# A one-core diffusion layer with expert retrieval: short blocks, the sparse tiles' end, and attention rows turned ahead

## The chip, the cores and the metric

The kernel runs on one core of a Trainium2 chip. The time is the device time of one execution in microseconds. The kernel before took 3622.6 us, the median of 3 runs (3621.92 to 3624.04).

The engines are named TensorE (PE in the profile; its weight loads are PEld), VectorE (DVE), ScalarE (ACT), GpSimd (POOL) and SyncE (SP). SyncE computes nothing here and issues DMAs; ScalarE and GpSimd issue some too.

## The reference, cut to what matters

One layer works on 9 tiles of 128 tokens: tile 0 is the prompt, tiles 1 to 8 are the latent tokens. Attention and retention give 512 columns each of a mix, an output projection follows, and then each token retrieves experts:

```python
x = x + g1 * (jnp.concatenate([att, ret], axis=-1) @ p['w_out'])
h2 = modulate(x, p['norm2_w'], sh2, sc2)
x = x + g2 * peer(h2, p['w_pq'], p['sub_keys1'], p['sub_keys2'], p['u_table'], p['v_table'])
...
# peer, per block of tokens xb
top_s, sel = lax.top_k(cand, PEER_TOPK)
eidx = jnp.take_along_axis(cidx, sel, axis=-1)
g = jax.nn.softmax(top_s, axis=-1).astype(xb.dtype)
act = jax.nn.gelu(jnp.einsum('thkd,td->thk', u_table[eidx], xb), approximate=False)
return jnp.einsum('thk,thkd->td', g * act, v_table[eidx])
```

There are 16384 experts, 8 heads with 16 experts each, so 128 picks per token, and u and v have 1024 columns. All data are float32.

## The kernel before, in words

The program is a row of stages with a barrier between them: modulation, projection (`stage_project`), query, key and value, attention, retention (`stage_retention`), scores (`stage_scores`) and experts (`stage_experts`). Inside a stage each engine has its own program, and semaphores order them.

**Projection.** The input projection goes by chunks of 320 columns over the 9 tiles. Beside it the table u is turned into rows: SyncE loads pieces of 512 KB, VectorE turns them, and ScalarE issues the store (`store_rows`, L573). In `late_chunk` (L589) ScalarE evicts tile t of a chunk and then stores turned piece t - 1, for t from 1 to 8. Four pieces are in the ring.

**Retention.** It begins with a chain of seven steps (`order`, L1317) that carries the backward state through the chunks: GpSimd scales the keys, TensorE multiplies into `bank_s` (L1413), VectorE updates the state (L1534). After the third step the first tile's queries and keys are turned. Then come the nine tiles: TensorE multiplies keys by queries into `bank_a` (L1445), VectorE masks them (L1567), TensorE multiplies by the values into `bank_o`, VectorE normalises and writes columns 512 to 1023 of `keep.mix` (L1619). Columns 0 to 511 hold attention's rows since the stage before.

**Scores.** For each tile GpSimd copies the row of the mix to `mx` (`mix_rows`, L1779), TensorE turns it by eight 128x128 transposes (`transpose_mix`, L1837), ScalarE copies the columns to `mT` (`mix_columns`, L1929), TensorE projects by `w_out` (L1845). VectorE gates (`gated_rows`, L2024), GpSimd adds the residual (L1786), ScalarE normalises, TensorE turns and multiplies by the keys (L1859), ScalarE keeps the scores (L1961), and VectorE takes the sixteen best twice and writes the pairs. The tiles go through this in turns (`in_turns`, L1739), several in flight. When the last tiles are being sorted, TensorE makes six *down products* ahead (`down_late`, L1906): u of one block of 128 experts by the normalised rows of the last three tiles, of which ScalarE takes the GELU and stores it to `act_dram`.

**Experts.** Tiles 0 to 2 are *sparse*: for each of the 128 picks (a *rank*) GpSimd gathers one row per token by an indirect DMA into one of two slots per tile (`gather`, L2524), first of u, which VectorE multiplies and sums (`dots`, L2647), and in the second half of v, which VectorE adds with its weight (`sums`, L2662). Tiles 3 to 8 are *dense*, in two groups of three tiles. A group goes through 128 blocks of 128 experts: the down product (24 matmuls, L2767, L2768, L2771), GELU (L2481), a product with the dense weights (`weigh`, L2633), and the *up product* of 18 matmuls (L2785). To keep float32's precision in a faster format, u, v, the rows and the weighted activations g are each split in a rounded part (hi, ScalarE) and a remainder (lo, VectorE).

`blocks` (L2318) gives each engine its order: in turn j TensorE does down j + 2 and up j + 1. ScalarE rounds u of j + 2, then g of j + 1 (`gelu_rounded`, L2487), then v of j + 2 (`split_v`, L2474). VectorE makes the u remainder, weighs j + 1, and then does `rest` (L2678): the ranks that fall due in this block, the g remainder (L2640) behind the first of a rank's three operations, and last the v remainder of j + 2 (L2622). How many ranks are due after block j of group g is the formula `ranks_after` (L2304), which counts a long block as three and a short one as one.

A block is *short* if its down product was made ahead. The last 22 blocks of the second group are (`AHEAD` = 6 + 16): six down products are made in the last sort and sixteen at the start of the experts' stage. In short blocks v goes through four places, since u's buffers are free, and SyncE loads v and the kept activation (192 KB) of a block when the weighing of three blocks before is done.

**The end.** SyncE loads x1 of the sparse tiles into u's and v's buffers when the last v remainder is done. VectorE multiplies the three sums by the gate (L2714) and adds x1 (L2717), then takes the three dense tiles, one product with the gate (`finished`, L2669) and one addition (`added`, L2675) each. SyncE stores the six tiles in that order.

## Time and profile before

| | |
|---|---|
| runs (median of 3) | 3622.6 us |
| profiled execution | 3620.35 us, of which the span is 3618.6 us |
| granted TensorE clock, mean | 0.978 of full speed |
| TensorE busy | 3438.1 us (95%) |
| VectorE busy | 2979.7 us (82%) |
| ScalarE busy | 1384.9 us (38%) |
| GpSimd busy | 1471.6 us (41%) |
| DMA | 1047.11 MB, 289 GB/s over the span |

Projection runs from about 110 to 400 us of the span, attention up to 738, retention from 740 to 828, scores from 836 to 1332, experts from there to the end. The first dense group begins near 1496 and the second near 2360. Times in the rows below are microseconds from the start of the span; a row's number after "x" is the count of like instructions merged in it. The time of a row of the timeline is that of its merged instructions together. "<-" names what ended an idle time.

### The profile page before, as it was taken

How to read it: one execution, taken by the hardware profiler on the slowest of the kernel's cores; microseconds unless marked ns; L12 is line 12 of the kernel's file. 1: busy time of each engine (PE TensorE's matmuls, PEld its weight loads, DVE VectorE, ACT ScalarE, POOL GpSimd, SP SyncE). 2: the span in 40 equal slices, each digit the busy share in tenths (PEclk: the TensorE clock that was granted, in tenths of full speed). 3: DMA queues.
4: the chain of work that ended last, by engine and by line, in shares of the span. 5: the costliest groups of instructions: out<-in, count | busy, mean ns of one | idle time of the engine just before them, and what ended most of it. 6: DMA issues, size and time to landing. Idle time of an engine off the chain costs nothing.

```text
span 3618.6 us, 55150 instructions
## 1 busy us (share of the span) xinstructions
PE 3438.1 (95%) x18166; PEld 2870.6 (79%) x18166; DVE 2979.7 (82%) x5751; ACT 1384.9 (38%) x2085; POOL 1471.6 (41%) x1110
## 2 busy tenths in 40 slices
PE   7899889987999969999999999999999999999998
PEld 2899769876444436789888988899888999999986
DVE  8455678864788899799999999988888989988887
ACT  7411454442122228444444444433333333333332
POOL 3222120052322210264444444454466776655651
PEclk9999999989999979999999999999999999999999
DMA  8699429855411128899999999999999999999996
GB/s 307 212 351 351 158 95 321 299 204 197 142 35 35 64 84 324 320 349 355 342 359 350 337 355 352 345 364 361 308 358 380 371 361 371 362 373 355 373 355 239
DMA packets 399089, 1047.11 MB, mean 289 GB/s; under 512 B 32042, under 2 KB 184974, under 8 KB 389618
## 3 DMA queue, kind: packets, MB, share of 16 engines
q0 software_dynamic: 133984, 504.42, 38.8%
q1 hardware_dynamic: 217212, 483.93, 36.7%
q10 hardware_dynamic: 47768, 57.31, 4.6%
q8 instruction: 52, 0.85, 0.1%
q14 instruction: 73, 0.60, 0.0%
HBM read 892.13 MB, written 153.40 MB: 289 GB/s over the span
## 4 chain that ended last, share of the span: by engine, by line
PE 55%; DMA 4%; DVE 2%; POOL 1%; issue 1%; ACT 0%; SPq 0%; ACTq 0%; DVEq 0%
PE p_y L2785 26%; PE p_a L2768 9%; PE p_a L2767 8%; PE p_a L2771 8%; PE pw L2202 2%; PE p_y L2742 1%; DMA weights_spill<-wt 1%; DMA rows<-in_v,pairsT 1%; POOL rows L2531 1%; DVE rows L2647 1%; DMA rows<-u_rows,pairsT 0%; PE p_a L2202 0%; DMA v_raw<-in_v 0%; DVE v_lo L2622 0%; DMA act_ahead<-pairsT 0%
## 5 line engine op out<-in xcount | busy, mean ns | idle before, releaser
L2531 POOL DMA_INDIRECT rows<-u_rows,pairsT x384 | 488.9, 1273 | 584.1 <-DVE pairsT L2647 534.3
L2531 POOL DMA_INDIRECT rows<-in_v,pairsT x384 | 587.0, 1529 | 341.0 <-DVE h_rows L2662 253.9
L2767 PE MATMUL p_a<-h_hi,u_hi 128*128 128x384 f32 x1872 | 629.1, 336 | 6.1 <-ACT pairsT L2481 5.2
L2768 PE MATMUL p_a<-h_lo,u_hi 128*128 128x384 f32 x1872 | 632.1, 338 | 0.0
L2662 DVE SCALAR_TENSOR_TENSOR h_rows<-rows,pairsT,h_rows 128x1024 f32<-128x1024 f32 x381 | 477.1, 1280 | 56.0 <-DMA rows<-in_v,pairsT 52.2
L2647 DVE CUSTOM_DVE_ANT_0 rows<-rows,h_rows 128x1024 f32<-128x1024 f32 x384 | 459.3, 1220 | 20.8 <-DMA rows<-u_rows,pairsT 20.4
L2785 PE MATMUL p_y<-v_hi,g_hi 128*128 128x512 f32 x1476 | 468.0, 398 | 1.2 <-ACT g_hi L2487 1.2
L2785 PE MATMUL p_y<-v_lo,g_hi 128*128 128x512 f32 x1476 | 458.0, 391 | 0.0
L2785 PE MATMUL p_y<-v_hi,g_lo 128*128 128x512 f32 x1476 | 376.7, 390 | 4.4 <-DVE g_lo L2640 4.4
L2771 PE MATMUL p_a<-h_hi,u_lo 128*128 128x384 f32 x1872 | 364.3, 335 | 5.5 <-DVE u_lo L2606 5.5
L2767 PEld LDWEIGHTS p_a<-h_hi,u_hi 128*128 128x128 f32 x1872 | 352.7, 188 | 16.7 <-issue 6.5
L2487 ACT ACTIVATE g_hi<-pairsT 128x384 fp32r<-128x384 f32 x256 | 134.7, 526 | 588.4 <-DVE pairsT L2633 580.8
L2768 PEld LDWEIGHTS p_a<-h_lo,u_hi 128*128 128x128 f32 x1872 | 352.6, 188 | 9.0
L2474 ACT ACTIVATE v_hi<-v_raw 128x1024 fp32r<-128x1024 f32 x246 | 259.3, 1054 | 232.6 <-PE p_y L2785 228.6
L2606 DVE TENSOR_TENSOR u_lo<-u_raw,u_hi 128x1024 fp32r<-128x1024 f32 x234 | 285.5, 1221 | 63.9 <-ACT u_hi L2460 63.0
L2771 PEld LDWEIGHTS p_a<-h_hi,u_lo 128*128 128x128 f32 x1872 | 328.8, 188 | 6.6 <-DVE u_lo L2606 6.6
L2785 PEld LDWEIGHTS p_y<-v_hi,g_lo 128*128 128x128 f32 x1476 | 277.6, 188 | 62.9 <-DVE g_lo L2640 5.2
L2785 PEld LDWEIGHTS p_y<-v_lo,g_hi 128*128 128x128 f32 x1476 | 277.1, 188 | 62.9
L2622 DVE TENSOR_TENSOR v_lo<-v_raw,v_hi 128x1024 fp32r<-128x1024 f32 x246 | 300.4, 1221 | 14.0 <-ACT v_hi L2474 10.6
L2785 PEld LDWEIGHTS p_y<-v_hi,g_hi 128*128 128x128 f32 x1476 | 268.0, 188 | 45.0 <-ACT g_hi L2487 1.8
L1859 PE MATMUL psc<-wc,hs 128*128 128x512 f32 x576 | 251.2, 595 | 0.0
L2210 ACT ACTIVATE wt<-pw 128x512 f32 (+1 forms) x144 | 157.1, 1091 | 238.6 <-PE pw L2202 197.8
(378 smaller groups left out, 5998.6 us busy)
## 6 DMA issues: line engine op xcount, KB each, us to landing
v_raw<-in_v SPq DMA_DIRECT2D x246, 512.0 KB
u_raw<-in_uT SPq DMA_DIRECT2D x234, 512.0 KB
w_ring<-weights_spill POOLq DMA_DIRECT2D x31, 1536.0 KB
wada<-in_w_ada SPq DMA_DIRECT2D x48, 512.0 KB, 7.0
u_rows<-pairsT ACTq DMA_DIRECT2D x48, 512.0 KB, 6.7
key_cols<-in_uT SPq DMA_DIRECT2D x48, 512.0 KB, 7.2
u_rows<-key_rows SPq DMA_DIRECT2D x48, 512.0 KB, 5.6
weights_spill<-wt SPq DMA_DIRECT2D x24, 1024.0 KB, 5.0
```

The source lines that it names most:

```text
L1859: last = nc.tensor.matmul(psc[:, 4 * b:4 * b + 4, :], hs[:, k, :], wc[:, k, 4 * b:4 * b + 4, :], start=k == 0, stop=k == KD - 1)
L2210: self.nc.scalar.activation(out.rearrange("p j b -> p b j"), banks[s % len(banks)], ACT.Copy, scale=1.0 / SHARE_UNIT).then_inc(self.pw_rea ...
L2474: nc.scalar.activation(hi, raw, ACT.Copy).then_inc(vhi_full, 1)
L2531: pool.indirect_dma_start(rows[s][n % SLOTS][:], None, (keep.u_rows, v_rows)[g], at).then_inc(rows_in[s][n % SLOTS], 16)
L2606: nc.vector.tensor_sub(u_lo[s][:], u_raw[s][:], u_hi[s][:].bitcast(F32)).then_inc(ulo_full, 1)
L2622: nc.vector.tensor_sub(lo, raw, hi.bitcast(F32)).then_inc(vlo_full, 1)
L2647: nc.vector.tensor_tensor_reduce(out=slot[:], in0=slot[:], in1=keep.h_rows[:, s, :], op0=ALU.mult, op1=ALU.add, scale=1.0, scalar=0.0, acc ...
L2662: nc.vector.scalar_tensor_tensor(out=total, in0=slot[:], scalar=share, in1=total, op0=ALU.mult, op1=ALU.add).then_inc(rows_used, 1)
L2767: nc.tensor.matmul(p_a[:, 0:GT], u_hi[s][:, k, :], h_hi[:, k, :], start=k == 0, stop=False)
L2768: nc.tensor.matmul(p_a[:, 0:GT], u_hi[s][:, k, :], h_lo[:, k, :], start=False, stop=False)
L2771: last = nc.tensor.matmul(p_a[:, 0:GT], u_lo[s][:, k, :], h_hi[:, k, :], start=False, stop=k == KD - 1)
L2785: last = nc.tensor.matmul(p_y[i][:, half, :], part[s][:, i * P:(i + 1) * P], vv[:, half * 512:(half + 1) * 512], start=begin, stop=stop)
```

## The change

- `AHEAD_SORTED` is 8 instead of 6, so the last 24 blocks of the second group are short. Five of the eight down products stand before the second-last pairs and three behind.
- In short blocks from the third on (`early_v`) ScalarE rounds v of j + 2 before it rounds g of j + 1, and VectorE makes the v remainder and the g remainder first and the due ranks after them. `ranks_after` gives one rank less from two blocks before the first short block to three blocks into them.
- The sparse tiles end elsewhere. GpSimd loads x1 into gather slot 0 of each sparse tile when the last rank but one is used, and adds the gated sums to it. VectorE multiplies by the gate in the last turns: two tiles inside `rest`, the third after the last block.
- In retention TensorE turns the attention half of a tile's mix (four transposes) in each step of the backward chain, three tiles in the last step, and ScalarE copies the columns back in place. The two banks of `bank_o` are used. In scores, four of eight columns come from there by a copy of GpSimd, which waits for the projection before; TensorE turns only the other four.
- In projection, ScalarE stores turned piece t behind the eviction of tile t, not of tile t + 1.

```diff
-AHEAD_SORTED = 6
+AHEAD_SORTED = 8
...
-                    if 1 <= t <= EARLY_PIECES:
-                        store_rows(c, t - 1)
+                    if t < EARLY_PIECES:
+                        store_rows(c, t)
...
+    mixed_in = lambda n: ([*range(STEPS - 1)] + [STEPS - 1, STEPS, STEPS + 1])[n:n + (1 if n < STEPS - 1 else 3)]
...
                 last.then_inc(sb_upd, 1)
+                for t in mixed_in(n):
+                    turn_mixed(t)
+
+            def turn_mixed(t):
+                wait_count(pe, mixed_kept, t - 1)
+                for h in range(HEADS):
+                    last = nc.tensor.transpose(bank_o[t % 2][:, h, :], keep.mix[:, t, h * P:(h + 1) * P], keep.ident)
+                last.then_inc(mixed_turned, 1)
...
+                if prompt:
+                    pe.wait_ge(mixed_kept, TILES)
...
-            order(nothing, copies, turn)
+            def keep_mixed(n):
+                for t in mixed_in(n):
+                    act.wait_ge(mixed_turned, t + 1)
+                    nc.scalar.activation(keep.mix[:, t, 0:HV], bank_o[t % 2][:].rearrange("p h c -> p (h c)"), ACT.Copy).then_inc(mixed_kept, 1)
+
+            order(keep_mixed, copies, turn)
...
-                nc.gpsimd.tensor_copy(mx[:], keep.mix[:, t, :]).then_inc(mx_full, 1)
+                nc.gpsimd.tensor_copy(mx[:], keep.mix[:, t, D // 2:D]).then_inc(mx_full, 1)
+
+            def copy_columns(t):
+                wait_count(pool, po_full, t)
+                nc.gpsimd.tensor_copy(mT[:, 0:KH, :].rearrange("p k c -> p (k c)"), keep.mix[:, t, 0:D // 2]).then_inc(mT_copied, 1)
...
-                for k in range(KD):
-                    last = nc.tensor.transpose(pT[:, k, :], rows[:, k * P:(k + 1) * P], keep.ident)
+                for k in range(KH):
+                    last = nc.tensor.transpose(pT[:, KH + k, :], rows[:, k * P:(k + 1) * P], keep.ident)
...
-                nc.scalar.activation(mT[:], pT[:], ACT.Copy).then_inc(mT_full, 1)
+                nc.scalar.activation(mT[:, KH:KD, :], pT[:, KH:KD, :], ACT.Copy).then_inc(mT_full, 1)
...
+    x1_sparse = [rows[s][0][:] for s in range(SPARSE)]
...
+    def early_v(n):
+        return ahead(n) and n >= AHEAD_AT + 2
...
-        return min(J, -(-J * passed // total) + (j >= 4) + (j >= 8))
+        turning = g == GROUPS - 1 and whole - 2 <= j < whole + 4
+        return min(J, -(-J * passed // total) + (j >= 4) + (j >= 8) - turning)
...
             def split(n, j, s):
+                if early_v(n):
+                    rounded_v(n, s)
                 if ahead(n):
                     return
...
             def split_v(n, j, s):
+                if not early_v(n):
+                    rounded_v(n, s)
...
+            for s in range(SPARSE):
+                pool.wait_ge(rows_used, (2 * J - 2) * SPARSE + s + 1)
+                pool.dma_start(x1_sparse[s], keep.x1_dram[s]).then_inc(xs_in[s], 16)
+            for s in range(SPARSE):
+                pool.wait_ge(xs_in[s], 16)
+                pool.wait_ge(sparse_mul, s + 1)
+                nc.gpsimd.tensor_add(x1_sparse[s], x1_sparse[s], keep.h_rows[:, s, :]).then_inc(sparse_full, 1)
...
                     behind = (g * J + j + 1, 1 - j % 2)
+                    if early_v(g * J + j + 2):
+                        split_v(g * J + j + 2, j % 2)
+                        remainder(*behind)
+                        for n in range(ranks_after(g, j - 1), ranks_after(g, j)):
+                            (dots, sums)[g](n)
+                        if j >= J - 4:
+                            sparse_gated(j - J + 4)
+                        return
...
-            dve.wait_ge(xs_in, 16 * SPARSE)
-            dve.wait_ge(rows_used, 2 * J * SPARSE)
-            for s in range(SPARSE):
-                nc.vector.tensor_mul(keep.h_rows[:, s, :], keep.h_rows[:, s, :], gate[:, 0 if s == 0 else 1, :]).then_inc(sparse_mul, 1)
-            for s in range(SPARSE):
-                dve.wait_ge(sparse_mul, s + 1)
-                nc.vector.tensor_add(x1_sparse[s], x1_sparse[s], keep.h_rows[:, s, :]).then_inc(sparse_full, 1)
+            sparse_gated(SPARSE - 1)
```

## Rows read from the trace of the kernel before

**Rows 1.** Table by stretches: us, busy of each engine, PEclk, DMA share, GB/s
```profile
2750.00:3490.00 740.00, 740.00 (x3743) 673.70 (x3742) 658.04 (x661) 267.61 (x356) 481.10 (x318) 1.00 0.99 367
...
3500.00:3560.00 60.00, 52.39 (x221) 41.97 (x220) 46.62 (x54) 19.02 (x25) 28.46 (x18) 0.97 0.97 349
```

**Rows 2.** Chain of waits in order of time: start us, us, what
```profile
3013.83 4.12 PE p_y L2785 x18
...
3022.14 4.12 PE p_y L2785 x18
...
3501.91 13.60 DMA rows<-in_v,pairsT
...
3519.03 5.79 PE p_y L2785 x18
...
3534.38 11.06 DMA v_raw<-in_v
...
3554.53 37.03 PE p_y L2785 x162
```

**Rows 3.** Timeline of TensorE at the end: start us, us, instruction
```profile
3494.07 1.55 PE L2771 MATMUL p_a<-h_hi,u_lo 128*128 128x384 f32 x8
...
3603.17 0.61 PE L2785 MATMUL p_y<-v_hi,g_lo 128*128 128x512 f32 x2
```

**Rows 4.** TensorE's waits, 3470 to 3620: us, times, longest us
```profile
PE p_y L2785 <- ACT g_hi L2487: 6.4, 3, 4.2
```

**Rows 5.** Timeline of VectorE at the end; in brackets idle time before
```profile
3511.33 1.28 DVE L2662 SCALAR_TENSOR_TENSOR h_rows<-rows,pairsT,h_rows 128x1024 f32<-128x1024 f32 x1 [3.04 <-DMA rows<-in_v,pairsT]
...
3517.87 0.55 DVE L2633 TENSOR_TENSOR pairsT<-pairsT,w_ring 128x384 f32<-128x384 f32 x1
...
3607.29 1.22 DVE L2669 TENSOR_TENSOR wt<-p_y,gate_peer 128x1024 f32<-128x1024 f32 x1
...
3613.33 1.22 DVE L2675 TENSOR_TENSOR x1g<-x1g,wt 128x1024 f32<-128x1024 f32 x1
```

**Rows 6.** TensorE's waits, 900 to 1275
```profile
PE pT L1867 <- issue: 3.9, 1, 3.9
```

**Rows 7.** VectorE's waits, 900 to 1275
```profile
DVE top L2095 <- ACT sc L1961: 27.4, 8, 7.0
```

**Rows 8.** Timeline of TensorE in the scores stage
```profile
836.29 1.94 PE L1837 MATMUL pT<-grid,mix 128*128 128x128 f32 x8 [6.68 <-POOLq L1813]
...
1140.06 1.04 PE L1837 MATMUL pT<-grid,mx 128*128 128x128 f32 x8
...
1140.93 13.90 PE L1859 MATMUL psc<-wc,hs 128*128 128x512 f32 x32
...
1275.15 15.65 PE L1912 MATMUL po<-w_out 128*128 128x384 f32 x48
...
1305.76 0.90 PE L1867 MATMUL pT<-grid,pairs 128*128 128x128 f32 x3 [14.96 <-DVE pairs L2090]
```

**Rows 9.** The page's costliest groups: count, busy us, mean ns, idle before
```profile
L2474 ACT ACTIVATE v_hi<-v_raw 128x1024 fp32r<-128x1024 f32 x246 | 259.3, 1054 | 232.6 <-PE p_y L2785 228.6
...
L2622 DVE TENSOR_TENSOR v_lo<-v_raw,v_hi 128x1024 fp32r<-128x1024 f32 x246 | 300.4, 1221 | 14.0 <-ACT v_hi L2474 10.6
```

**Rows 10.** Timeline of GpSimd in the scores stage: the residual
```profile
1140.18 2.35 POOL L1786 TENSOR_TENSOR x<-x,xn 128x1024 f32<-128x1024 f32 x1 [21.47 <-DVE xn L2024]
```

**Rows 11.** Timeline of VectorE in the retention stage
```profile
764.28 0.69 DVE L1567 TENSOR_TENSOR aT<-bank_a,decay_T 128x512 f32<-128x512 f32 x1 [0.55 <-PE bank_a L1445]
...
775.09 0.69 DVE L1619 TENSOR_TENSOR mix<-on,sg 128x512 f32<-128x512 f32 x1
...
783.85 1.28 DVE L1619 TENSOR_TENSOR mix<-on,sg 128x512 f32<-128x512 f32 x1
```

**Rows 12.** Timeline of ScalarE's DMA issues at the end of the projection
```profile
394.73 0.56 ACTq L575 DMA_DIRECT2D u_rows<-pairsT  x1
...
398.23 0.56 ACTq L575 DMA_DIRECT2D u_rows<-u_rows_more  x1
```

More of the change, by code:

```diff
@@ L1312, in stage_retention @@
     decays_full, waited = sem("decays_full"), sem("aggr_waited")
+    mixed_turned, mixed_kept = sem("mixed_turned"), sem("mixed_kept")
+    mixed_in = lambda n: ([*range(STEPS - 1)] + [STEPS - 1, STEPS, STEPS + 1])[n:n + (1 if n < STEPS - 1 else 3)]
     stats_full, var_full, std_full, rec_full, on_full, mix_done, fin_full, st_out, mask_full = (
@@ L1630, in stage_scores @@
     wc = m.sb("wc", [P, KD, G, P])
-    mx = m.sb("mx", [P, D])
+    KH = KD // 2
+    mx = m.sb("mx", [P, D // 2])
     mT = m.sb("mT", [P, KD, P])
@@ L1677, in stage_scores @@
     wc_full, wc_read_a, wc_read_d = sem("wc_full"), sem("wc_read_a"), sem("wc_read_d")
-    mx_full, mt_full, mT_full, po_full, x_in, x1_full, x1_out, ss, rms, rec, xn_full = (
-        sem(x) for x in ("mx_full", "mt_full", "mT_full", "po_full", "xt2_in", "x1_full", "x1_out", "ss2", "rms2", "rec2", "xn2_full"))
+    mx_full, mt_full, mT_full, mT_copied, po_full, x_in, x1_full, x1_out, ss, rms, rec, xn_full = (
+        sem(x) for x in ("mx_full", "mt_full", "mT_full", "mT_copied", "po_full", "xt2_in", "x1_full", "x1_out", "ss2", "rms2", "rec2", "xn2_full"))
     ht_full, hs_full, h2_out, psc_full, sc_full, dve_t, e_in, e_out, pairs_full, pt_full, pairs_read, gated, idxf_full, step_full, hot_full, picked = (
@@ L1804, in columns @@
                     mix_rows(t + 2)
+                    copy_columns(t + 2)
                 if projects:
@@ L1814, in before @@
                 pool.sem_inc(e_in, 1)
+                copy_columns(0)
                 for p in range(RAWS):
@@ L1817, in before @@
                 mix_rows(1)
+                copy_columns(1)
                 residual(0)
@@ L1829, in transpose_mix @@
                 pe.wait_ge(mx_full, t + 1)
-                rows = keep.mix[:, 0, :] if isinstance(t, int) and t == 0 else mx[:]
+                rows = keep.mix[:, 0, D // 2:D] if isinstance(t, int) and t == 0 else mx[:]
                 if isinstance(t, int) and t == 1:
@@ L1841, in project @@
                 pe.wait_ge(mT_full, t + 1)
+                pe.wait_ge(mT_copied, t + 1)
                 wait_count(pe, gated, t)
@@ L1916, in _ @@
             pairs_to_columns(TILES - 3)
-            for i in range(0, 3):
+            for i in range(0, 5):
                 down_late(i)
             pairs_to_columns(TILES - 2)
-            for i in range(3, AHEAD_SORTED):
+            for i in range(5, AHEAD_SORTED):
                 down_late(i)
@@ L2006, in _ @@
             exps(TILES - 2)
-            for i in range(0, 3):
+            for i in range(0, 5):
                 gelu_late(i)
             keep_pairs(TILES - 2)
-            gelu_late(3)
+            gelu_late(5)
             exps(TILES - 1)
-            for i in range(4, AHEAD_SORTED):
+            for i in range(6, AHEAD_SORTED):
                 gelu_late(i)
@@ L2236, in stage_experts @@
     x1 = [m.sb(f"x1g{i}", [P, D]) for i in range(GROUP)]
-    x1_sparse = [u_raw[0][:].rearrange("p k c -> p (k c)"), u_raw[1][:].rearrange("p k c -> p (k c)"), v_raw[0][:]]
     w = WeightSteps(nc, sem, m, keep, keep.pairsT[:, 2, DENSE_AT:DENSE_AT + N_KEYS * WeightSteps.IN // 2].bitcast(F16))
@@ L2277, in stage_experts @@
     rows_in = [[sem(f"rows_in{s}{i}") for i in range(SLOTS)] for s in range(SPARSE)]
-    rows_used, rows_gelu, sums_done, xs_in, sparse_mul, sparse_full, sparse_out = (
-        sem(x) for x in ("rows_used", "rows_gelu", "sums_done", "xs_in", "sparse_mul", "sparse_full", "sparse_out"))
+    rows_used, rows_gelu, sums_done, sparse_mul, sparse_full, sparse_out = (
+        sem(x) for x in ("rows_used", "rows_gelu", "sums_done", "sparse_mul", "sparse_full", "sparse_out"))
     x1_in, y_out = [sem(f"x1_in{i}") for i in range(GROUP)], [[sem(f"y_out{g}{i}") for i in range(GROUP)] for g in range(GROUPS)]
+    xs_in = [sem(f"xs_in{s}") for s in range(SPARSE)]
     h_hi_full, h_lo_full, uhi_full, ulo_full, vhi_full, vlo_full, a_full, gelu_full, g_full, ghi_full, glo_full, y_step, y_tile, y_mul, y_full = (
@@ L2462, in split_v, with rounded_v @@
             def split_v(n, j, s):
+                if not early_v(n):
+                    rounded_v(n, s)
+            def rounded_v(n, s):
                 act.wait_ge(*v_loaded(n, s))
@@ L2675, in added, with sparse_gated @@
                 nc.vector.tensor_add(x1[i][:], x1[i][:], y[i]).then_inc(y_full, 1)
+            def sparse_gated(s):
+                dve.wait_ge(rows_used, (2 * J - 1) * SPARSE + s + 1)
+                dve.wait_ge(gate_in, 16)
+                nc.vector.tensor_mul(keep.h_rows[:, s, :], keep.h_rows[:, s, :], gate[:, 0 if s == 0 else 1, :]).then_inc(sparse_mul, 1)
             for g in range(GROUPS):
@@ L2710, in _ @@
                 blocks(dve, g, split, weigh, first, between, weights=lambda n, s: w.vector(dve, n, s), rest=rest, unroll=True)
-            dve.wait_ge(xs_in, 16 * SPARSE)
-            dve.wait_ge(rows_used, 2 * J * SPARSE)
-            for s in range(SPARSE):
-                nc.vector.tensor_mul(keep.h_rows[:, s, :], keep.h_rows[:, s, :], gate[:, 0 if s == 0 else 1, :]).then_inc(sparse_mul, 1)
-            for s in range(SPARSE):
-                dve.wait_ge(sparse_mul, s + 1)
-                nc.vector.tensor_add(x1_sparse[s], x1_sparse[s], keep.h_rows[:, s, :]).then_inc(sparse_full, 1)
+            sparse_gated(SPARSE - 1)
             for i in range(GROUP):
```

3 lines of the change are left out of this document (removed).

## The prediction

> **What bounds the kernel now.** I began with the busy table by stretches. In the dense expert stage TensorE is busy 740 of 740 us from 2750 to 3490 while the DMA engines move 367 GB/s at a share of 0.99 [rows 1]: two resources are full at once, and TensorE still never waits. In the next 60 us it is busy 52.39 us, at nearly the same DMA share (0.97). The chain of waits then shows the pace: one up product of 18 matmuls each 8.31 us in a long block (3013.83 to 3022.14), and nine short blocks in 37.03 us, 4.11 each [rows 2]. So one down product is worth 8.31 - 4.11 = 4.20 us of TensorE.
>
> The last down product starts its final part at 3494.07, so the first of the 24 remaining up products starts at about 3495.5; the last ends at 3603.17 + 0.61 = 3603.8 [rows 3]. That is 108.3 us for 24 x 4.11 = 98.6: 9.7 us are lost. The list of TensorE's waits names three for g_hi, 6.4 us together [rows 4], and the block after the longest of them takes 5.79 instead of 4.11 [rows 2], 1.7 more: 8.1 of the 9.7. Behind the longest wait stands VectorE: it stood 3.04 us for gathered rows (3511.33), then had the rest of that rank, g_lo and v_lo in front of the next weighing at 3517.87 [rows 5]. The gather link in the chain took 13.60 us [rows 2].
>
> After TensorE VectorE has the end to itself: the dense tiles' six operations run from 3607.29 to 3613.33 + 1.22 = 3614.55 [rows 5], 10.8 us after the last product; the span ends 4.05 us later.
>
> In the scores stage TensorE has one wait of 3.9 us between 900 and 1275 [rows 6], and VectorE waits 27.4 us there for the scores to be kept [rows 7]: TensorE bounds it up to the last tiles, VectorE's sort after them.
>
> **The change part by part.**
>
> *Two more down products in the last sort.* Blocks 104 and 105 of the second group become short: 2 x 4.20 = 8.4 us leave TensorE where it is full. They are done in the last sort, where three products took 15.65 us (5.2 each) and TensorE then stood 14.96 us for VectorE's pairs [rows 8]. Two more take 10.4 and fit, leaving some 4.5; their two loads and results go through queues idle there. If the cover failed, at most the uncovered part of 10.4 would be paid. I take 0 (bounds 0 and +4). -8.4.
>
> *v first, and fewer ranks at the turn.* Now, in a short block, ScalarE rounds v of block n+2 after g of block n+1, and VectorE makes the v remainder after the rank's three sums; a late gather therefore holds v_lo and the next weighing. After the change ScalarE rounds v ahead of g, and VectorE makes v_lo and g_lo first and the sums last. A late gather then only delays the weighing one block on, with a product of 4.11 us still to run on TensorE. VectorE needs per short block about 0.55 + 1.22 + 0.55 = 2.3 us [rows 5, 9], and 3 x 1.28 = 3.8 more where a rank falls [rows 5]: about 6.1 against 4.11, repaid by the blocks without one. By the formula of the ranks blocks 105 and 106 now get none, then 107, 108 and 109 one each, then 112, 114, 117 and 120. Only 109 is tight: its gather is issued when the rank of 107 is used, some 8 us earlier, against a link of 13.60 [rows 2], so VectorE waits some 5 us there; with up to two blocks of lead I leave TensorE 3.5 us of stall in all. It also has to fit the DMA: from block 104 to 120, 17 x 0.72 MB of v and activations, six ranks of 1.57, two weight chunks of 1.57, together 24.8 MB in 17 x 4.11 = 70 us, 355 GB/s, against 367 sustained in the long blocks [rows 1]. So it is nearly full, and bounds are 0 (no stall left, -9.7) and the old loss again or half as much more (0 to +5). I take 9.7 - 3.5 = 6.2. -6.2.
>
> *The sparse tiles' end.* VectorE loses three additions there, and two of three gate products move into the last short blocks, where no rank is left; the third runs while TensorE still multiplies. The loads of x1 go into free gather slots on GpSimd's queue, behind the last gather, about ten blocks (40 us) before the end. The first dense tile is complete two tiles (2 x 1.36 us) before the last; from there the six operations need 7.26 us (3607.29 to 3614.55), so VectorE ends 7.26 - 2.7 = 4.6 us after TensorE instead of 10.8. -6.1. GpSimd's addition of this size takes 2.35 us [rows 10]; the third can start about 5.5 us before TensorE's end and so is done before the first dense tile. Bounds: -3.7 if one addition falls into VectorE's end, -6.2.
>
> What VectorE does when GpSimd works beside it is seen in retention: the same product of 128x512 took 0.69 us alone and 1.28 beside a GpSimd operation [rows 11]. The Trainium skill (SBUF — State Buffer, "Who interferes with whom") says that a VectorE instruction with two inputs in SBUF and a GpSimd one that reads SBUF don't overlap: the later waits. By that rule an addition could hold VectorE for up to 2.35 us and the sum would be -3.7 here; the row agrees in kind.
>
> *Attention rows turned early.* In the scores stage each tile keeps four of eight transposes. Eight take 0.87 us (1140.06 to 1140.93), so 0.44 goes from each of seven tiles inside the full stretch: -3.05; VectorE's waits of 3.4 us a tile [rows 7] leave room. At the start eight take 1.94 us [rows 8]; half of it, half of ScalarE's copy and the same for the second tile are some 1.8; the weight products behind it need loads whose issue follows TensorE only in part. I take -1.2 (bounds 0 and -1.8). GpSimd copies two halves instead of a whole, with one wait more, for the previous projection; behind it stands the residual, which needs that projection anyway. Together -4.2.
>
> In retention four transposes per step are added, and three tiles in the last. A step's four (0.44, or 0.97 at the slow rate of 836.29 [rows 8]) lie beside VectorE's update, except in the third step, where other transposes already follow. After the last step TensorE goes straight on to bank_a, and VectorE waits 0.55 us for it [rows 11]. Twelve transposes come in between, 1.3 to 2.9 us, and one copy of ScalarE between two of them, about 0.6. ScalarE's two sigmoids and their table load move behind the copies, and the next key copies behind them. Sum 2.3 (fast) to 4.5 (slow); below, 0 if VectorE catches up. I take +2.5, near the fast row.
>
> *Stores of turned keys one step earlier.* The projection's last store of 512 KB is issued at 398.23, 3.5 us after the one before [rows 12], behind the last eviction, and the stage can't end before it has landed. It moves ahead by one eviction, and a smaller spill of 160 KB is last. -1.5 (bounds 0 and -3.5): about half, as the spill must land too.
>
> **Sum.** -8.4 - 6.2 - 6.1 - 4.2 + 2.5 - 1.5 = -23.9 us. The profiled execution took 3620.35 (span 3618.6 and 1.75 around it), 2.25 below the median 3622.6. On the median: 3598.7, so 3599.
>
> **Rivals.**
>
> *The DMA decides the turn.* Eight ranks instead of six, in shorter blocks, at 355 of 367 GB/s: gathers stay late and the loss is 10 to 15 us instead of 3.5. For it: the 13.60 us link. Against it: long blocks run at 367 without a stall, and two turns have no rank. 3599 + 6.5 to 11.5, about 3607.
>
> *GpSimd holds the end.* One addition lies in VectorE's end, or an addition is later than thought: 3599 + 2.4 = 3601.4, and 3605 if nothing of the tail is won. For it: the doubled product in [rows 11]. Against it: VectorE has nothing to do in those us.
>
> *The early edits don't pay.* Retention costs 4.5, the scores start and projection give nothing: 3599 + 2 + 1.2 + 1.5 = 3604.
>
> *Slower: v stands in front of g.* ScalarE now waits for v of block n before it rounds g of n-1, and that load is issued only after the weighing of n-3. Three blocks can't be shorter than the load plus 0.5 issue, 1.05 rounding, 1.22 v_lo [rows 9] and twice 0.55, about L + 4. The longest seen is 11.06 us [rows 2]: at that for every block 5.0 us each, 0.9 x 24 = 22 us, and the time is 3617. Above 11.8 the whole gain is gone; at 13 it is 37 us and 3632. Against it: nine blocks at 4.11 in the chain waited for none.
>
> **How the numbers follow.** Forecast 0.65 (its own range 3592 to 3605), DMA at the turn 0.15, GpSimd 0.07, early edits 0.07, v in front of g 0.06 (two thirds of it beyond 3630). The range takes the first four with their bounds: low, no stall left and the start and projection whole, 3599 - 3.5 - 0.6 - 1.5 - 2.5 (retention free) = 3591; high, the DMA case with its 11.5, 3611. Less than about 0.2% (7 us) can't be told from no change here. Faster 0.88, same 0.07 (v in front of g at 11 us, or DMA and early edits together), slower 0.05.
>
> **What would show it.** In the changed kernel: 24 short blocks, the last 26 up products in about 107 us plus at most some 4 of TensorE waits; VectorE's last addition some 5 us after the last product; five down products ahead of the second-last pairs and still a wait for VectorE; seven turned halves of 0.44 us; bank_a of retention's first tile about 2 us later. It is wrong if TensorE's waits for g_hi in the short blocks stay above 8 us, if ScalarE waits for v there in most blocks, or if the last sort ends later.

## The result, and the profile after

The changed kernel takes 3615.1 us (median of 14 runs, 3609.6 to 3627.1) beside 3623.5 for the kernel before in the same session: a ratio of 0.9978, interval [0.9971, 0.9985]. That is 8 us faster, a third of the 24 forecast, and outside the range of 3591 to 3611. The profiled execution took 3617.4 us (span 3615.6), 2.3 above its median.

I read the end of the experts' stage first. Here are TensorE's timeline, its waits, and the table by stretches of the changed kernel (lines have moved: L2819 is the end of a down product, L2833 the up product):

```profile
3480.53 1.55 PE L2819 MATMUL p_a<-h_hi,u_lo 128*128 128x384 f32 x8
...
3606.37 0.61 PE L2833 MATMUL p_y<-u_hi,g_lo 128*128 128x512 f32 x2
```

```profile
PE p_y L2833 <- ACT g_hi L2521: 13.8, 11, 3.7
```

```profile
2750.00:3480.00 730.00, 730.00 (x3692) 664.57 (x3691) 653.41 (x655) 264.03 (x351) 472.40 (x317) 1.00 0.99 369
3482.00:3607.00 125.00, 111.16 (x469) 87.64 (x467) 94.25 (x107) 37.38 (x50) 51.03 (x29) 0.99 0.78 277
```

In the long blocks both resources are as full as before ([rows 1]: 367 GB/s). The last down product is done at 3481.9, the last up product at 3607.0: 26 up products in 125.1 us. One of them takes 4.08 us where nothing waits (in the chain of [rows 2], 4.11), so 106.1 us are work and 19.0 are lost. Before, it was 108.3 for 24 [rows 3], 10.4 lost. TensorE's waits for g_hi rose from 6.4 us in 3 to 13.8 in 11 [rows 4]. Of what ScalarE waited for there, the waits for v are nearly all new (v_raw, and u_raw, since u's buffers are places for v in short blocks):

```profile
ACT g_hi L2521 <- DVE pairsT L2674: 32.6, 15, 4.2
ACT v_hi L2508 <- DMA v_raw<-in_v: 21.7, 6, 8.6
ACT u_hi L2508 <- DMA u_raw<-in_v: 18.8, 8, 4.9
```

They are 40.5 us together, where it was 2.5 before. The chain of waits shows the loop that this makes (start us, us, what):

```profile
3497.46 2.47 DVE h_rows L2703 x2
3499.93 0.48 DVE pairsT L2674
...
3500.43 0.33 SPq L2427
...
3500.80 10.81 DMA v_raw<-in_v
...
3511.63 1.06 ACT v_hi L2508
...
3513.86 0.55 DVE g_lo L2681
3514.41 2.71 DVE h_rows L2703 x3
...
3517.92 0.55 DVE pairsT L2674
```

VectorE sums a rank (h_rows), then weighs (pairsT). Only then may SyncE ask for the kept activation (L2427) and, behind it in its queue, for the next v. That takes 10.81 us; ScalarE rounds it and only then g; VectorE makes g_lo and sums the next rank. Nothing of TensorE is in this piece. VectorE's own waits in these blocks are 19.7 us for the rounded v, and 7.2 for two kept activations that came late too.

The end, and the tiles of the scores stage, came out as forecast:

```profile
3604.30 1.23 DVE L2710 TENSOR_TENSOR wt<-p_y,gate_peer 128x1024 f32<-128x1024 f32 x1 [1.60 <-PE p_y L2833]
...
3610.34 1.23 DVE L2716 TENSOR_TENSOR x1g<-x1g,wt 128x1024 f32<-128x1024 f32 x1
```

```profile
837.29 1.09 PE L1862 MATMUL pT<-grid,mix 128*128 128x128 f32 x4 [6.70 <-POOLq L1836]
...
1140.99 0.60 PE L1862 MATMUL pT<-grid,mx 128*128 128x128 f32 x4
1141.42 13.90 PE L1885 MATMUL psc<-wc,hs 128*128 128x512 f32 x32
...
1275.24 25.97 PE L1938 MATMUL po<-w_out 128*128 128x384 f32 x80
1305.78 0.90 PE L1893 MATMUL pT<-grid,pairs 128*128 128x128 f32 x3 [4.58 <-DVE pairs L2116]
```

VectorE ends 4.6 us behind TensorE instead of 10.8 [rows 5]. Half a tile is turned in 0.43 us (1140.99 to 1141.42) instead of 0.87 [rows 8]. Five down products stand ahead of the second-last pairs, which start at 1305.78 as before (1305.76 in [rows 8]), and 4.58 us of the 14.96 are left.

### The profile page after: what moved, and what is told of

Read it like the earlier page. It is cut to its first block, busy times and chain, and to the rows that moved or that the text cites. A ratio compares the mean times of both kernels' runs of the same rounds, so it can differ in the third digit from the quotient of the medians.

```text
span 3615.6 us, 55127 instructions
## 1 busy us (share of the span) xinstructions
PE 3446.7 (95%) x18150; PEld 2870.8 (79%) x18150; DVE 2974.9 (82%) x5746; ACT 1386.0 (38%) x2092; POOL 1478.6 (41%) x1125
## 4 chain that ended last, share of the span: by engine, by line
PE 54%; DMA 4%; DVE 2%; issue 1%; POOL 1%; ACT 0%; SPq 0%; DVEq 0%; ACTq 0%
PE p_y L2833 26%; PE p_a L2816 8%; PE p_a L2815 8%; PE p_a L2819 8%; PE pw L2228 2%; DMA weights_spill<-wt 1%; PE p_y L2790 1%; DMA rows<-in_v,pairsT 1%; DMA v_raw<-in_v 1%; DVE h_rows L2703 1%; POOL rows L2565 0%; DVE rows L2688 0%; DMA rows<-u_rows,pairsT 0%; DMA x1g<-h_spill 0%; DMA u_raw<-in_v 0%
## 5 line engine op out<-in xcount | busy, mean ns | idle before, releaser
L2833 PE MATMUL p_y<-v_hi,g_hi 128*128 128x512 f32 x1464 | 466.3, 400 | 6.6 <-ACT g_hi L2521 6.6
L2833 PE MATMUL p_y<-v_lo,g_hi 128*128 128x512 f32 x1464 | 455.4, 392 | 0.0
L2833 PE MATMUL p_y<-v_hi,g_lo 128*128 128x512 f32 x1464 | 373.3, 390 | 4.2 <-DVE g_lo L2681 4.2
L2819 PE MATMUL p_a<-h_hi,u_lo 128*128 128x384 f32 x1856 | 360.4, 335 | 5.4 <-DVE u_lo L2647 5.4
L2819 PEld LDWEIGHTS p_a<-h_hi,u_lo 128*128 128x128 f32 x1856 | 325.2, 188 | 6.5 <-DVE u_lo L2647 6.5
L2833 PEld LDWEIGHTS p_y<-v_lo,g_hi 128*128 128x128 f32 x1464 | 275.9, 188 | 62.9
L2833 PEld LDWEIGHTS p_y<-v_hi,g_lo 128*128 128x128 f32 x1464 | 275.4, 188 | 62.3 <-DVE g_lo L2681 5.1
L2833 PEld LDWEIGHTS p_y<-v_hi,g_hi 128*128 128x128 f32 x1464 | 266.2, 189 | 51.6 <-ACT g_hi L2521 8.9
```

The costliest lines, as they stand in the source:

```text
L2819: last = nc.tensor.matmul(p_a[:, 0:GT], u_lo[s][:, k, :], h_hi[:, k, :], start=False, stop=k == KD - 1)
L2833: last = nc.tensor.matmul(p_y[i][:, half, :], part[s][:, i * P:(i + 1) * P], vv[:, half * 512:(half + 1) * 512], start=begin, stop=stop)
```

## The experiments

"Lost" below is the time from the first up product behind the last down product to the end of the last one, less 4.08 us for each; "v" is ScalarE's wait for v in that stretch. Both are from one trace of each kernel, in us; the kernel before and b2, whose short blocks are the same, lose 10.4 each. Ratios are to the kernel before, each from runs of its own session.

```
kernel (short blocks)                          lost   v      ratio [95%]
before (22)                                    10.4    2.5   1
changed (24)                                   19.0   40.5   0.9978 [0.9971, 0.9985]
e1  v asked a block earlier (24)               10.8    7.6   0.9958 [0.9944, 0.9971]
e2  g first, ranks last (24)                   23.9    4.1   0.9984 [0.9975, 0.9993]
e3  old order (24)                             12.3    6.4   0.9960 [0.9947, 0.9974]
e4  ranks at the turn kept (24)                16.8   42.2   0.9975 [0.9965, 0.9985]
b1  before + eight in the sort (24)            10.3    5.6   0.9968 [0.9956, 0.9980]
b2  before + the early parts (22)              10.4    2.6   0.9985 [0.9975, 0.9994]
b3  before + the sparse tiles' end (22)        11.2    3.0   0.9990 [0.9980, 1.0000]
b4  before + new order, fewer ranks (22)       10.9   32.0   0.9994 [0.9983, 1.0004]
e5  old order, ranks spread (24)               12.7    6.5   0.9948 [0.9935, 0.9961]
e6  e5 + v asked a block earlier (24)          12.1    0.0   0.9950 [0.9937, 0.9963]
e7  ranks spread + v asked earlier (24)         6.0   10.5   0.9941 [0.9927, 0.9954]
e8  ranks spread (24)                          13.4   46.2   0.9957 [0.9942, 0.9973]
e9  sums of the last ranks thin (24)            9.4   44.8   one run
e10 six in the sort (22)                       13.6   36.8   0.9984 [0.9975, 0.9993]
e11 weight chunk thin (24)                     15.9   36.5   one run
e12 e7 + ten in the sort (26)                   7.8   10.2   0.9951 [0.9938, 0.9965]
```

**e1: v asked a block earlier.** In the short blocks SyncE asks for v of the next block (`LEAD_V = 1`) before it waits to ask for the kept activation of this one:

```diff
...
+                for d in (range(LEAD_V + 1) if n == AHEAD_AT else [LEAD_V]):
+                    if n + d < GROUPS * J:
+                        load_v(n + d, j + d, (s + d) % 2)
...
+                sp.wait_ge(g_full, n)
+                sp.dma_start(act_g[s], keep.act_dram[n - AHEAD_AT]).then_inc(ahead_in[s], 16)
```

> The changed kernel, with one thing different: in short blocks SyncE issues the load of v for block n+1 ahead of the kept activation of block n, so a v load no longer stands behind the activation load that waits for a weighing; it goes out about one block (4 us) earlier. In the changed kernel the last 26 up products take 125.1 us (3481.9 to 3607.0) for 26 x 4.08 = 106.1, and ScalarE waits 40.5 us for v. Theory A (v is asked too late, and g stands behind it): ScalarE's waits for v fall below 15 us, the 26 products take 109 to 114 us, the time falls by 11 to 16 us against the changed kernel, about 0.994 of the kernel before. Rival B (the DMA engines are full at the turn, a load lands late whenever it is asked): waits and products stay within 3 us, 0.998. Rival C (VectorE is the bound, its 6.1 us in blocks with a rank): also within 3 us, but ScalarE's waits for v fall.

The waits for v went from 40.5 to 7.6 us, and 8.2 of the 19.0 us came back (116.9 us for the 26 products, some 3 more than theory A allowed). Rival B falls: the loads of v take as long as before (3.3 to 13.6 us), but asked earlier most land in time. By the ratio this is 7 us against the changed kernel, where theory A had 11 to 16. What stays lies mainly in the blocks with a rank, of 5.2 to 5.7 us, which is what rival C names.

**e2 and e3: the order undone, half and wholly.** e2 puts g before v on ScalarE and g_lo before v_lo on VectorE, with the ranks still last; e3 goes back to the old order. The diff is shortened, and its comments are mine.

```diff
-                if early_v(n):
-                    rounded_v(n, s)      # e2, e3: v behind g again, in split_v
...
-                        split_v(g * J + j + 2, j % 2)
                         remainder(*behind)
+                        split_v(g * J + j + 2, j % 2)      # e2; in e3 the old rest() whole
```

> The changed kernel with the order of the short blocks half undone: ScalarE rounds g of a block before v of the next again, VectorE makes g's remainder, then v's, and the ranks stay last. Theory A (g stands behind a late v on ScalarE): g no longer waits, TensorE's waits for g_hi in the short blocks fall from 13.8 us to under 6, 26 products in 109 to 115 us, 10 to 16 us less than the changed kernel, 0.994 to 0.9955 of the kernel before. Rival B (full DMA engines): v itself is late for its own block, 120 us or more, within 3 us of the changed kernel. Rival C (VectorE's 6.1 us in blocks with a rank): 120 or more as well, and a little worse than the changed kernel, as VectorE now waits 0.6 us for g in each block.

> The changed kernel with the order of the short blocks undone wholly: ScalarE g then v, VectorE the ranks with g's remainder behind the first operation, v's remainder last. 24 short blocks, the fewer ranks at the turn, the sparse tiles' end, the attention rows and the stores stay. Theory A (the new order is what costs): the 26 last products take 110 to 117 us instead of 125.1, 8 to 15 us less than the changed kernel, 0.994 to 0.996 of the kernel before. Rival B (full DMA engines) and rival C (VectorE): 122 us or more, as late gathers hold v's remainder again, so the same or up to 5 us slower than the changed kernel, 0.998 to 0.9995.

e2 went against theory A: ScalarE hardly waits for v (4.1 us), and still 23.9 us are lost. Its VectorE timeline shows why:

```profile
3509.13 0.55 DVE L2671 TENSOR_TENSOR pairsT<-pairsT,w_ring 128x384 f32<-128x384 f32 x1
3510.27 0.56 DVE L2678 TENSOR_TENSOR g_lo<-pairsT,g_hi 128x384 fp32r<-128x384 f32 x1 [0.59 <-ACT g_hi L2518]
3511.22 1.23 DVE L2660 TENSOR_TENSOR u_lo<-u_raw,u_hi 128x1024 fp32r<-128x1024 f32 x1 [0.39 <-ACT u_hi L2505]
3512.36 3.67 DVE L2700 SCALAR_TENSOR_TENSOR h_rows<-rows,pairsT,h_rows 128x1024 f32<-128x1024 f32 x3
3515.95 0.55 DVE L2671 TENSOR_TENSOR pairsT<-pairsT,w_ring 128x384 f32<-128x384 f32 x1
```

From one weighing to the next a block with a rank takes VectorE 6.82 us, of which it stands 1.0 for ScalarE's g and v. TensorE's blocks there take 6.8 too. Rival C had foreseen this, a little worse than the changed kernel. With v first VectorE makes v's remainder while ScalarE rounds g, and the block takes 5.66. But it takes 5.66 in the old order too, where the first sum of the rank fills the wait for g: there the new order saves nothing. e3 loses 12.3, 118.4 us in all, just above theory A's 110 to 117 and below the rivals' 122: it waits little for v (6.4 us), and has blocks of 5.66 as well.

**e4: the ranks at the turn kept** (without `- turning`).

> The changed kernel without the term that gives one rank less around the first short block: one rank falls there in the long blocks' last and the early short ones. If the fewer ranks are what saves something at the turn: the products of the first eight short blocks take 5 to 10 us longer, and the time is 3 to 8 us above the changed kernel. Rival (the late loads of v set the turn, the ranks fill VectorE's waits): within 2 us.

16.8 against 19.0 us lost, 0.9975 against 0.9978: no difference that can be told. The rival holds: fewer ranks at the turn bought nothing.

**b1 to b4: each part alone on the kernel before.**

> The kernel before with one part of the change alone: eight down products in the last sort, so 24 short blocks, in the old order and with the old ranks. Prediction's term: -8.4 us (two blocks of 4.2), the last sort no later, 0.9977 of the kernel before. Theory now (short blocks with a rank cost VectorE about 5.7 us, and two more short blocks bring one or two more such blocks): -4 to -6 us, the products after the last down product lose 12 to 15 us against 10.4 in the kernel before. Rival (DMA engines full over the whole second group, so less TensorE work buys nothing): -1 to +1 us.

> The kernel before with the early parts of the change alone: attention rows turned in retention, half the transposes in the scores stage, the stores one step earlier. Prediction's terms: -4.2 + 2.5 - 1.5 = -3.2 us, 0.9991. Theory now (the scores stage starts on loads of the query weights, whose end moves by some us from run to run and takes up what is won before it; 0.44 us of seven tiles stays): -2 to -4 us, stage of retention as long as before, first transposes of the normalised rows as far behind the start of the stage or farther. Rival (nothing stays, as in the trace of the changed kernel, where the experts' stage began at 1333.3 in both): within 1 us.

> The kernel before with the sparse tiles' end alone moved to GpSimd and into the last blocks. Prediction's term: -6.1 us, 0.9983; VectorE's last addition 4.6 to 5.1 us behind the last product instead of 10.8. Rival (an addition of GpSimd holds VectorE in the end, where TensorE waits for VectorE's g remainder): -3.7 us, last product 1 to 2 us later in its region.

> The kernel before with the new order of the short blocks and the fewer ranks at the turn alone, 22 short blocks. Prediction's term: -6.2 us, 0.9983. Theory now (v's load, asked behind a weighing that stands behind the ranks, holds g): the 24 products behind the last down product take 112 to 120 us instead of 108.3, ScalarE waits 25 us or more for v, +4 to +12 us, 1.001 to 1.0033.

As times they are 11.6, 5.4, 3.6 and 2.2 us (interval of each about 3.5 to 4.5 either way), 22.8 together where the prediction had 23.9 and the whole change gives 8. So the parts are not additive. The sum of the singles is known only to some 8 us (an estimate from their intervals), and that it comes so near the forecast is luck, as they miss their terms by 2 to 4 us either way; but the losses in the short blocks, 10.3 in b1 and 10.9 in b4 against 19.0, say the same. In b1 TensorE lost no more than before (10.3 us), and the full gain came, more than the theory I then had. In b4 the theory was wrong in its size: the waits for v are there (32.0 us), but the 24 products took 108.8 us, as long as in the old order (108.3). So a wait of ScalarE for v does not cost TensorE as much as it lasts; and of the 6.2 us forecast for the new order nothing shows in the short blocks even when it stands alone.

**e5 to e8: ranks spread, v asked earlier, and both.** Spread means one rank every 2.4 blocks from the first short block to the sixth from the end:

```diff
+        if g == GROUPS - 1 and j >= whole:
+            at = ranks_after(g, whole - 1)
+            return min(J, at + (J - at) * (j - whole + 1) // (J - 5 - whole))
```

> The changed kernel with the old order of the short blocks (as e3) and its last eight ranks spread evenly: one each after blocks 106, 108, 111, 113, 115, 118, 120 and 122 instead of 104, 107, 108, 109, 112, 114, 117 and 120. In e3 the 26 products take 118.4 us, 12.3 above 26 x 4.08, and each short block with a rank close behind another takes 5.66. Theory A (three ranks in a row are too many for VectorE, which needs 5.66 us in such a block, and pays back only over rank-free blocks): with one rank per 2.4 blocks VectorE needs 5.66 + 1.4 x 2.3 = 8.9 of 9.8 us, the excess falls to 4 to 8 us, 4 to 8 us less than e3, 0.994 of the kernel before. Rival (the DMA engines set it: 9 ranks of 1.57 MB and 24 blocks of 0.9 MB at 365 GB/s are 98 us from the first short block on, whatever the order): excess 10 to 13 us, the same as e3 within 2 us.

> As e5, with the loads of v one block ahead of the activations as in e1. With the old order ScalarE waited only 6.4 us for v in e3, so if theory A holds this adds 0 to 2 us to e5's gain; if v's loads still pace it, 3 us or more; the activations are asked later and may cost what v wins (rival: 0 to 3 us slower than e5).

> The changed kernel in its own order (v first, ranks last), with the ranks spread as in e5 and the loads of v one block ahead as in e1. Theory A (two faults of the change, late asking and crowded ranks, each by itself): e1 lost 10.8 us in the 26 products, here 4 to 8, about 4 us less than e1, 0.994 to 0.995 of the kernel before. Rival (the order itself, v in front of g, costs beside the late asking): more than 9 us lost, and slower than e6 by 3 us or more.

> The changed kernel with its last eight ranks spread evenly as in e5, and nothing else: v's loads stay where the change has them. It splits e7's gain (6.0 us lost in the 26 products instead of 19.0). Theory A (crowded ranks and late asking add up: each alone gives about half): 11 to 14 us lost, ScalarE still waits 25 to 40 us for v. Rival (without three ranks in a row v is asked in time by itself): 8 us or less lost, ScalarE waits under 15 us. Rival (asking early is all): 17 us or more.

e5 and e6 did not lose less than e3, against theory A. The last two blocks hold 4.3 to 4.4 us of it (1.0 in e3): there the sparse tiles' gate products now follow close on the last rank, and in e5 VectorE's g_lo takes 2.1 us instead of 0.55 beside GpSimd's additions, so that the second-last block took 6.9 us. e6 has no wait for v at all, so late loads of v are not what remains. e7 lost 6.0, the least of all, and TensorE's waits for g_hi fell to

```profile
PE p_y L2843 <- ACT g_hi L2531: 3.9, 4, 1.3
```

So late asking (8.2 us back alone, e1) and crowded ranks (5.6 alone, e8) are two faults, and mended together give 13.0 of the 19.0 back. The rival of e7 falls too: with both mended v first loses less than the old order (6.0 against 12.1 in e6, of which 4.4 are those two blocks), though by the times alone, 0.9941 and 0.9950, the two can't be told apart. e7 has the lowest ratio of the study, about 21 us under the kernel before.

**e9 and e11: VectorE's time and the transfers, apart.** e9 sums 64 of 1024 columns of the last nine ranks; e11 loads 2 of the 24 parts of one chunk of weights.

> The changed kernel, in which VectorE sums only 64 of 1024 columns of the last nine ranks, those of the short blocks (the rest of these sums is left out); the gathers move as many bytes as before. It separates VectorE's time from the transfers. Theory A (the rank sums of 3.7 us in VectorE hold the next weighing, and with it the next load of v): blocks of 5.66 us vanish, the 26 products fall from 125.1 to 108 to 114 us, ScalarE waits under 25 us for v instead of 40.5. Rival (transfers alone): 120 us or more, ScalarE's waits for v as long or longer.

> The changed kernel with the second-last chunk of the dense weights cut to 2 of its 24 parts (the weights of 8 blocks are wrong for most tokens), so that 1.4 MB less is moved just when blocks 106 to 110 need their v; all else stays. Theory A (the transfers that meet there make v late): the block of 7.92 us becomes 4 to 6, ScalarE's wait for v of 8.6 us falls below 4, the products lose 14 to 16 us instead of 19.0. Rival (v is late because it is asked late, whatever else is moved): 18 us or more lost, the long block stays.

e9 lost 9.4 us instead of 19.0, and the row of 5.66 blocks behind the turn is gone; five blocks of 5.3 to 6.6 us are left. But ScalarE still waits, contrary to what I expected:

```profile
ACT u_hi L2508 <- DMA u_raw<-in_v: 23.0, 8, 6.0
ACT v_hi L2508 <- DMA v_raw<-in_v: 21.8, 8, 5.7
```

So the sums explain about half of the loss, and v's late loads stay without them. In e11 the block of 7.92 us took 5.36, and 3.1 us of the loss went: the chunk of 1.57 MB that meets the load of 10.81 us is part of it. The longest wait for v fell only to 6.1 us, not below 4 as theory A had it.

**e10: six down products in the sort.**

> The changed kernel with six down products in the last sort again, so 22 short blocks; order, ranks at the turn, sparse end and early parts stay. Alone on the kernel before, the new order lost 10.9 us in its 24 last products, as much as the old; in the changed kernel it loses 19.0 in 26. Theory A (the two more short blocks put the three ranks, the weight chunk and the loads of v onto one another, and eat their own gain): 24 products in 108 to 111 us, 10 to 13 lost, and a time within 3 us of the changed kernel's. Rival (the loss of 19.0 comes from elsewhere in the change, the sparse end or the early parts): 17 us or more lost here too, and the time 6 to 10 us above the changed kernel.

22 short blocks lose 13.6 us instead of 19.0, and the time (0.9984) is some 2 us above the changed kernel's, inside both intervals. So of the 8.4 us that the two short blocks bring, 5.4 are lost again in the short blocks. The 13.6 lie between theory A (10 to 13) and its rival (17 or more): 2.7 more than in b4, which has the same short blocks and order. Where these come from is open.

**e12: ten down products in the sort.**

> e7 (new order, ranks spread, v's loads one block ahead) with ten down products in the last sort instead of eight, six before the second-last pairs and four after. In the changed kernel TensorE still stood 4.6 and 6.1 us for VectorE's pairs there; one product takes 5.2. Theory A (a short block is worth 4.2 us as long as v and the ranks keep up): two more short blocks give 8.4, the last sort costs 0 to 1 us more, 5 to 8 us less than e7, 0.992 of the kernel before, at most 9 us lost in the 28 products. Rival (the DMA engines are full to 3580 already): more than 12 us lost, and within 2 us of e7.

No gain over e7. The short blocks did well (7.8 us lost), and the last sort had room: six products stand ahead of the second-last pairs, four behind them; TensorE no longer waits ahead of these pairs, and of its waits for VectorE's pairs 1.96 us remain, ahead of the last ones. What was won went back in the long blocks. TensorE's waits there, 2640 to 3100, for the u remainder that VectorE makes behind its ranks:

```profile
PE p_a L2829 <- DVE u_lo L2657: 10.6, 6, 3.8
```

In e7 they are 6.2 us, in the kernel before 5.5. From the first up product of the stage to the last down product's end e12 needs 1970.1 us and e7 1978.3, 8.2 less for two long blocks fewer, where 16.6 should go. With fewer long blocks the same 128 ranks fall closer, at 369 GB/s, which I take for the reason without a run that shows it:

```profile
2750.00:3460.00 710.00, 705.58 (x3556) 641.66 (x3557) 632.93 (x636) 254.15 (x341) 483.09 (x309) 1.00 0.99 369
```

TensorE is idle 4.4 us there, where it is 1.5 in e11 and at most 0.2 in every other kernel. Most of it is one block of 13.1 us in which VectorE has two ranks to sum and waits for their rows.

## Why the prediction was wrong, step by step

Against the profiled execution the forecast was 3596.5 and the trace says 3617.4, 20.9 more. 14.7 of them are in the short blocks, 2.6 in the long ones, 3.7 ahead of the experts' stage, nothing in the end.

**The step that failed: "v first, and fewer ranks at the turn", -6.2.** I forecast 3.5 us of stall in all and named 8 us of waits for g_hi as what would prove it wrong; it was 13.8, and 19.0 lost. Even alone (b4) the step left 10.9 us lost where 10.4 were lost before. Two things were mis-sized.

First, "about 6.1 against 4.11, repaid by the blocks without one". A block with a rank does take VectorE 5.66 us, but little is repaid: in this program g_hi of a block waits for TensorE's product two blocks before, so VectorE gets no more than a block ahead, and the five ranks at the turn (two, and three in a row) cost 1.2 to 1.9 us each, 7.8 together. e9, without these sums, gets 9.6 of the 19.0 back; e8, with them spread, 5.6.

Second, the rival "v stands in front of g" was the right mechanism, and I gave it 0.06. Its formula was L + 4 us for three blocks. The chain, further on:

```profile
3524.56 7.63 DMA v_raw<-in_v
...
3535.89 11.44 DMA v_raw<-in_v
...
3550.04 3.67 DVE h_rows L2703 x3
...
3554.58 5.77 DMA u_raw<-in_v
...
3567.61 7.09 DMA u_raw<-in_v
```

The pieces from one load to the next are 11.33 us for a load of 7.63, 18.7 for one of 11.44 and 13.0 for one of 5.77. The first is L + 4 (11.6); the others are L + 4 plus the 3.67 us of a rank (19.1 and 13.4). The piece of 23.8 us behind the load of 10.81 holds two ranks. I had left the rank's sums out of the loop, although the change moved them in front of the weighing that releases the load. With them it decides from L = 4.6 us on (12.24 - 4 - 3.67) instead of 8, and the 22 loads of v asked from 3483 us on take 6.9 us in the median. I also argued against it with nine blocks in which nothing waited; in these v was asked in the old order. e1 gives 8.2 us back with nothing but the order of two DMA issues. That the measured time lies near this rival's 3617 is chance: it had loads of 11 us in every block.

**"Two more down products", -8.4.** Right alone: b1 gave 11.6 us, in which 8.4 lies, with no stall more. In the change, 5.4 of it went in the short blocks (e10). The sum treated the parts as separate; my reading, argued and not shown by a run, is that the two blocks more and the new order draw on one slack, the time between a weighing and the next v. Why exactly two short blocks do this is settled in part: the weight chunk that meets the loads is 3.1 us of the loss (e11), the rest is open. In the long blocks hardly anything went: from the first up product to the last down product kernels with 24 and 22 short blocks differ by 16.1 us in the mean of twelve and five traces, not 16.6, and single traces of either kind lie 3 to 4 us apart. The 2.6 of the one trace are mostly this spread; 0.9 of them arise behind the turn of the groups, where four blocks instead of three are held up.

**"The sparse tiles' end", -6.1.** Right in the trace, to 0.1 us (4.6 us behind the last product). Alone the time gained 3.6 us, [0, 7.2]. GpSimd's additions did hold VectorE, in the short blocks. VectorE, then GpSimd:

```profile
3593.39 3.42 DVE L2663 TENSOR_TENSOR u_lo<-u_raw,u_hi 128x1024 fp32r<-128x1024 f32 x1
```

```profile
3593.16 2.57 POOL L2618 TENSOR_TENSOR rows<-rows,h_rows 128x1024 f32<-128x1024 f32 x1 [25.59 <-DVE h_rows L2721]
```

The remainder, 1.22 us otherwise, took 3.42 and ended 1.1 us after the addition: it began beside it and ran behind it. The Trainium skill (SBUF — State Buffer, "Who interferes with whom") says that a VectorE instruction with two SBUF inputs and a GpSimd one that reads SBUF do not overlap, and the later waits whole. The trace agrees. It cost TensorE nothing here, as v was two blocks ahead by then (its blocks stay at 4.08); in b3, in the old order, the second-last block took 5.0 us. The third addition fell beside VectorE's product from PSUM, which took its usual 1.23 us (1.22 in [rows 5]).

**"Attention rows turned early", -4.2 + 2.5.** The seven tiles gave 3.05 us, to the digit: from the first normalised rows to the last, 344.4 us in each of four traces without the early parts and 341.4 in each of fourteen with them. Retention was forecast 2.5 longer and is 0.1 shorter in the mean (95.2 and 95.3 us): its first bank_a does begin 1.4 us later behind the chain's start (23.2 and 21.8 us), and the end shows nothing of it (the last section says what the clock does there). The start of the scores stage was forecast 1.2 shorter, and the stretch up to the first normalised rows is 60.7 us in the mean (57.2 to 65.3) instead of 59.5. TensorE's granted clock goes with it: for the same work TensorE is busy 47.9 us at a granted clock of 0.95 in e2, where the stretch takes 57.3, and 54.2 at 0.83 in e7, where it takes 65.3 and the waits for loads are 2.4 us longer as well. In the four traces without the early parts the clock is 0.92 to 0.93. I had put no term for the clock there; why it differs from run to run is open.

**"Stores one step earlier", -1.5.** The next stage began 1.3 us earlier in the mean (402.5, 400.2 to 405.2, against 403.8). All early parts together are 2.0 us at the first up product, less than the run-to-run spread of 12 us there; by the times b2 gave 5.4 us, [2, 9]. The 3.2 forecast lie between. The 3.7 missing in the one trace lie within that spread.

So one term failed by itself (the new order, which saves nothing in the short blocks even alone), one failed beside it (the two blocks more), and the others hit or missed by 2 to 3 us either way (retention, the start of the scores): each part's cost had been read from a trace in which the others were not there.

## What to carry to other kernels

When an edit moves work in front of an instruction that releases a load, write down the loop that this closes (release, issue, landing, every operation up to the next release) with all the work that the same edit puts into it, and divide by the blocks it covers. Look at what stands in a DMA queue ahead of the load that matters: putting v's load ahead of a small load that waits was worth about as much here (7 us) as the whole change (8). And when two parts of a change draw on the same slack, price them together; singles that add up are no evidence for the sum.

## What the runs showed that I had not expected

- More work went with a faster TensorE. Retention's chain got 36 transposes, and the granted clock between 740 and 770 is higher; before, then after:

```profile
740.00:770.00 30.00, 21.49 (x120) 20.09 (x120) 15.85 (x38) 9.26 (x18) 18.64 (x17) 0.72 0.98 374
```

```profile
740.00:770.00 30.00, 22.45 (x151) 20.66 (x152) 14.60 (x37) 14.25 (x27) 15.70 (x15) 0.83 0.94 360
```

  The transposes fill waits of 1.3 us between the steps. The first bank_a then ran at the upper of the two levels (1.06 us for its eight products, 1.88 before, mostly at the lower one), and so it did in all fourteen traces with the transposes. Without them it did in one of four (b4, whose stage is also the shortest of these, 94.4 us against 95.5 to 95.9). Over the 22 us from the chain's first product the clock is 0.66 to 0.94 with them and 0.58 to 0.73 without, so the ranges overlap: that the transposes raise it is likely, and not shown for each run.
- One load of 512 KB takes 4.3 to 13.0 us from issue to landing within 75 us of the changed kernel: 10.81 beside a chunk of 1.57 MB and a rank of as much, and 13.0 for the one behind it. Without most of that chunk (e11) the two take 8.3 and 10.4.
- With the same early parts the first up product of the experts' stage begins at 1494.9 to 1507.0 us in fourteen traces. A part worth 3 us is told from a count of its own rows, not from the total.
